# Latents' input moved to GpSimd's queue, the opening in the order of the transfers, and the latents' Fourier tiles inside the context's q/k/v tiles

### Which function is being tuned?

```python
sh1, sc1, g1, sh2, sc2, g2 = split(silu(cond) @ w_ada[l] + b_ada[l], 6)   # one for context, one for latents
h = x * (1 + sc1) + sh1                       # modulate
f, q, k, v = split(h @ w_in, [512, 1024, 1152])
q, k = rms_norm_head(q, q_g), rms_norm_head(k, k_g)
# latents only: q, k rotated by the 2-D rope, cached keys and values appended
attn = block_attention(q, k, v)
out = concat([fourier_mix(f), attn]) @ w_out  # fourier_mix: real part of fft2 over tokens and 64 channels
x = layer_norm(ALPHA * x + g1 * out)
# then conv_ffn, and a second layer with a gated conv mixer and conv_ffn
```

### Which lines change?

The latents' input is no longer loaded by SyncE but by GpSimd's queue, behind the second q/k/v weight slice, its last two channel slices into the memory of `rstd_sb` and `nmr_sb`. The Fourier weights are loaded between the slices of `w_ada`. Each slice of `w_ada` gets its bias and scale by itself, the context's slices are modulated as soon as theirs is there, and TensorE adds their share to six open Fourier tiles. The latents are modulated in steps 2 and 3 of `qkv_pass`, and their Fourier tiles are made in steps 4 to 7, two in each, through one bank. The later slices of `w_ada` are used in other steps, and the tables are loaded later.

```diff
--- before.py
+++ after.py
@@ -94,7 +94,11 @@
             pass
 
 
-MOD_ACT = (2, 4, 7)
+MOD_ACT = (2, 5)
+MOD_ACT_1 = {1: 2, 4: 3}
+MOD_DVE_1 = {2: (0, 2), 3: (3, 5, 6, 7)}
+SCALE_IN = (2, 3, 3, 3, 4, 4, 4, 5)
+F1_AT = {4: (0, 1), 5: (2, 3), 6: (4, 5), 7: (6, 7)}
 MIXED = (("tr", 1, 7), ("q16k", 1, 7), ("rt", 1, 7), ("nv", 6), ("nv", 7))
 ENGINES = ["pe_done", "act_done", "dve_done", "pool_done"]
 NSLOT = 5
@@ -108,8 +112,9 @@
 
 def load_order():
 
-    order = [(("ada", 0, s), ("ada", 0, s)) for s in range(6)]
-    order += [(("f", k), ("f", 1, 7)) for k in range(2)]
+    first = [(("ada", 0, s), ("ada", 0, s)) for s in range(6)]
+    f = [(("f", k), ("f", 1, 7)) for k in range(2)]
+    order = first[0:3] + f[0:1] + first[3:5] + f[1:2] + first[5:6]
     order += [(("qkv", k), ("qkv", 1, 7)) for k in range(2)]
     order += [(("ada", 0, s), ("ada", 0, s)) for s in range(6, 16)]
 
@@ -151,8 +156,8 @@
     return slot, before
 
 
-ADA_AT = {2: 6, 4: 7, 6: 8}
-ADA_AT.update({8 + i: 9 + i for i in range(7)})
+ADA_AT = {3: 6, 6: 7}
+ADA_AT.update({8 + i: 8 + i for i in range(8)})
 UNITS = 96
 ADA1_AT = {6: 0, 14: 1, 22: 2, 30: 3, 38: 4, 46: 5, 52: 6, 56: 7, 60: 8, 62: 9, 64: 10, 68: 11, 72: 12, 74: 13, 78: 14,
            85: 15}
@@ -281,10 +286,13 @@
     qT.append(carve(XB, 4096).rearrange("p (j t) -> p j t", t=T))
     kT.append(carve(XB, 2 * KT).rearrange("p (k t) -> p k t", t=KT))
     va.append(carve(XB, 12 * 132).rearrange("p (i k n) -> p i k n", k=2, n=66))
+    assert o <= 12288
+    o = 12288
     pT0 = carve(XB, 4096)
     pT = [pT0[:, i * 1024:(i + 1) * 1024] for i in range(4)]
     GP = pT0.rearrange("p (c s q n) -> p c s q n", s=2, q=4, n=128)
     assert o <= 2 * 8 * T
+    xin1 = [xs_[1][:, c, :] for c in range(6)] + [rstd_sb, nmr_sb]
     dftc = RSTD[:, :].bitcast(BF16).rearrange("p (s n) -> p s n", n=512)
     o = 0
     q32 = [carve(CONVR, 640).rearrange("p (h d) -> p h d", d=64) for _ in range(2)]
@@ -336,7 +344,7 @@
 
 
     names = list(ENGINES) + ["vec_in", "cbf_in", "rope_in", "dftp_in", "dftc_in", "dfts_in", "ck_in", "cv_in"]
-    names += ["x%d%d_in" % (h, c) for h in range(2) for c in range(8)]
+    names += ["x%d%d_in" % (h, c) for h in range(2) for c in range(8)] + ["xin%d_in" % c for c in range(8)]
     names += ["y%d%d_out" % (h, c) for h in range(2) for c in range(8)]
     names += ["y1%dh_out" % c for c in range(8)]
     names += ["nk%d_out" % i for i in range(2)] + ["nv%d_out" % i for i in range(2)]
@@ -386,16 +394,34 @@
                              start=start and jj == 0 and k == 0, stop=k == 7, skip_group_check=True)
             ins.then_inc(*C.inc("pe_done", "ada", l, s))
 
-        def f_pass(h):
-            for i in range(8):
-                b = i % 4
-                claim([b], ("fS", h, i))
+        def f_step(h, i, k, b):
+
+            pe.wait_ge("w", "f", k // 4)
+            pe.wait_ge("md", h, k)
+            w = wslot("f", k // 4)[:, 512 * (k % 4):512 * (k % 4) + 512]
+            ins = mm(bank(b), hh[h][:, k, i * 128:(i + 1) * 128], w, start=k == 0, stop=k == 7)
+            if k == 7:
+                ins.then_inc(*C.inc("pe_done", "f", h, i))
+
+        def f_tile(h, i, b):
+
+            claim([b], ("fS", h, i))
+            for k in range(8):
+                f_step(h, i, k, b)
+
+        def opening():
+
+            for i in range(6):
+                claim([i], ("fS", 0, i))
+            for s in range(6):
+                claim([6 + s % 2], ("modraw", 0, s))
+                ada_mms(0, s, bank(6 + s % 2)[:, 0:6], True)
                 for k in range(8):
-                    pe.wait_ge("w", "f", k // 4)
-                    pe.wait_ge("md", h, k)
-                    w = wslot("f", k // 4)[:, 512 * (k % 4):512 * (k % 4) + 512]
-                    ins = mm(bank(b), hh[h][:, k, i * 128:(i + 1) * 128], w, start=k == 0, stop=k == 7)
-                ins.then_inc(*C.inc("pe_done", "f", h, i))
+                    if SCALE_IN[k] == s:
+                        for i in range(6):
+                            f_step(0, i, k, i)
+            f_tile(0, 6, 6)
+            f_tile(0, 7, 7)
 
         def transposes(h, i):
             b = 4 + i % 2
@@ -425,7 +451,7 @@
         def dft_prompt(n):
 
             sq, c0 = n // 2, 2 * (n % 2)
-            b = 6 + n % 2
+            b = 6
             claim([b], ("Gb", 0, n))
             pe.wait_ge("dftp")
             for cc in range(2):
@@ -482,6 +508,8 @@
                     dft_channels(0, i // 2, i % 2, 7)
                 if g > 1:
                     transposes((g - 2) // 8, (g - 2) % 8)
+                for n in F1_AT.get(g, ()):
+                    f_tile(1, n, 7)
             for c in range(4):
                 dft_channels(1, c, 0, 2 * (c % 2))
                 dft_channels(1, c, 1, 2 * (c % 2) + 1)
@@ -768,11 +796,7 @@
                     ins.then_inc(*C.inc("pe_done", "up", l, h, c, part))
                     mean_owed()
 
-        for s in range(6):
-            claim([s % 4], ("modraw", 0, s))
-            ada_mms(0, s, bank(s % 4)[:, 0:6], True)
-        f_pass(0)
-        f_pass(1)
+        opening()
         qkv_pass()
         attention_prompt()
         attention_sample()
@@ -804,10 +828,16 @@
         def activate(out, in_, func, scale=1.0, bias=0.0):
             return act.e.activation(out=out, in_=in_, func=func, scale=scale, bias=bias)
 
-        def f_pass(h):
-            for i in range(8):
-                act.wait_ge("f", h, i)
-                activate(fS[h][:, i, :], bank(i % 4), AF.Copy).then_inc(*C.inc("act_done", "fS", h, i))
+        def f_copy(h, i, b):
+            act.wait_ge("f", h, i)
+            activate(fS[h][:, i, :], bank(b), AF.Copy).then_inc(*C.inc("act_done", "fS", h, i))
+
+        def modulate(h, c, x):
+
+            act.wait_ge("x", h, c)
+            act.wait_ge("a1s", SCALE_IN[c])
+            activate(hh[h][:, c, :], x, AF.Identity, scale=dvs(0, h, A1S, c),
+                     bias=mod[:, 0, 2 * c + h:2 * c + h + 1]).then_inc(*C.inc("act_done", "md", h, c))
 
         def root(h, i):
             p = i % 2
@@ -859,16 +889,18 @@
         def qkv_pass():
             for g in range(16):
                 h, i = divmod(g, 8)
-                if g == 0:
-                    for c in range(8):
-                        act.wait_ge("md", 1, c)
+                for c, at in MOD_ACT_1.items():
+                    if at == g:
+                        modulate(1, c, xin1[c])
                 qkv_tile(g)
                 act.wait_ge("G", h, i)
                 if h == 0:
                     sq, c0 = i // 2, 2 * (i % 2)
                     activate(GP[:, c0:c0 + 2, :, sq, :],
-                             bank(6 + i % 2).rearrange("p (c s n) -> p c s n", s=2, n=128), AF.Copy).then_inc(
+                             bank(6).rearrange("p (c s n) -> p c s n", s=2, n=128), AF.Copy).then_inc(
                         *C.inc("act_done", "Gb", 0, i))
+                    for n in F1_AT.get(g, ()):
+                        f_copy(1, n, 7)
                 else:
                     activate(GS[:, i // 2, i % 2, :], bank(6), AF.Copy).then_inc(*C.inc("act_done", "Gb", 1, i))
                     fold_prompt(i // 2, i % 2)
@@ -1021,12 +1053,9 @@
         act.wait_ge("vec")
         activate(scT[:, :], vslice("cond"), AF.Silu).then_inc(*C.inc("act_done", "scT"))
         for c in MOD_ACT:
-            act.wait_ge("x", 0, c)
-            act.wait_ge("dv_in")
-            activate(hh[0][:, c, :], xs_[0][:, c, :], AF.Identity, scale=dvs(0, 0, A1S, c),
-                     bias=mod[:, 0, 2 * c:2 * c + 1]).then_inc(*C.inc("act_done", "md", 0, c))
-        f_pass(0)
-        f_pass(1)
+            modulate(0, c, xs_[0][:, c, :])
+        for i in range(8):
+            f_copy(0, i, i)
         qkv_pass()
         for u in range(16):
             exponential(0, u)
@@ -1089,22 +1118,35 @@
                 ins = ts(dv[:, l, h, A1S, :], m[:, 8:16, h], 1.0, None, ALU.add, ALU.bypass)
             ins.then_inc(*C.inc("dve_done", "dv_a", l))
 
-        def modulation_in():
+        def modulation_in(s):
+
+            m = mod[:, 0, 6 * s:6 * s + 6].rearrange("p (j c) -> p j c", c=2)
+            dve.wait_ge("ada", 0, s)
+            tt(m, bank(6 + s % 2)[:, 0:6].rearrange("p (j c) -> p j c", c=2),
+               vslice("bada", 3 * s, 3).unsqueeze(2).broadcast_to([128, 3, 2]), ALU.add).then_inc(
+                *C.inc("dve_done", "modraw", 0, s))
+            chunks = [c for c in range(8) if SCALE_IN[c] == s]
+            if chunks:
+                dve.wait_ge("modraw", 0, s)
+                j = 8 + chunks[0] - 3 * s
+                for h in range(2):
+                    ins = ts(dv[:, 0, h, A1S, chunks[0]:chunks[-1] + 1], m[:, j:j + len(chunks), h], 1.0, None,
+                             ALU.add, ALU.bypass)
+                ins.then_inc(*C.inc("dve_done", "a1s", s))
+
+        def modulate(h, c, x):
+            dve.wait_ge("a1s", SCALE_IN[c])
+            dve.wait_ge("x", h, c)
```

(66 more changed lines are left out.)

### What did one profiled run look like?

How to read it: one execution, slowest core, us unless ns; L and a number is a source line. 1 busy time by engine, 2 the same in 40 slices (tenths; PEclk the granted TensorE clock), 3 DMA queues, 4 the chain that set the end, 5 groups by cost and what they waited for, 6 DMA issues and landing times.

```text
span 1546.6 us, 21824 instructions; the slowest of 8 cores (1541.8 to 1546.6 us)
## 1 busy us (share of the span) xinstructions
PE 1427.4 (92%) x8144; PEld 668.7 (43%) x8144; DVE 1044.5 (68%) x1078; ACT 656.7 (42%) x724; POOL 482.2 (31%) x379
## 2 busy tenths in 40 slices
PE   0577979899999999999999999999999999999994
PEld 0234544454444444444444444444444444444442
DVE  0126863377877777999723876977998525999547
ACT  0234478884444332555411433324555313444323
POOL 1013712212443623344422004004444322344431
PEclk9989999969999999999999999999999999999997
DMA  9965527796444543444544425434444533555693
GB/s 184 221 165 101 105 36 111 109 158 153 80 76 74 94 84 55 69 82 74 102 77 82 76 41 103 75 55 69 82 70 84 97 65 63 113 111 114 110 172 109
DMA packets 39767, 150.77 MB, mean 97 GB/s; under 512 B 5360, under 2 KB 7920, under 8 KB 39408
## 3 DMA queue, kind: packets, MB, share of 16 engines
q0 software_dynamic: 29584, 124.14, 47.5%
q1 hardware_dynamic: 10080, 25.24, 5.2%
HBM read 264.05 MB, written 9.44 MB: 177 GB/s over the span
## 4 chain that ended last, share of the span: by engine, by line
PE 84%; DVE 5%; DMA 3%; ACT 3%; SPq 3%; issue 2%; DVEq 0%; ACTq 0%
PE psall L376 84%; DMA x<-xT 3%; SPq L1642 3%; DVE convr L1051 2%; ACT x L805 1%; ACT convr L805 1%; DVE convr L1160 1%; DVE x L1051 1%; DVE convr L1060 0%; PE psall L664 0%; DVE x L1054 0%; DVE h L1060 0%; DVE actr L1051 0%; DVE x L1060 0%; DVE actr L1060 0%
## 5 line engine op out<-in xcount | busy, mean ns | idle before, releaser
L376 PE MATMUL psall<-h,slot 128*128 128x512 bf16 x3840 | 843.7, 380 | 1.7 <-DVE x L1054 1.7
L376 PEld LDWEIGHTS psall<-h,slot 128*128 128x128 bf16 x3840 | 373.4, 98 | 446.5 <-issue 6.8
L1054 DVE SCALAR_TENSOR_TENSOR convr<-psall,vec,convr 128x1023 f32<-128x1023 f32 (+1 forms) x352 | 447.1, 1279 | 70.1 <-ACT convr L805 51.1
L376 PE MATMUL psall<-actr,slot 128*128 128x512 bf16 x1664 | 360.8, 379 | 2.4 <-DVE x L1054 2.4
L805 ACT ACTIVATE convr<-psall,vec 128x1024 f32<-128x1024 f32 x176 | 196.1, 1114 | 296.5 <-POOL actr L1538 170.7
L376 PEld LDWEIGHTS psall<-actr,slot 128*128 128x128 bf16 x1664 | 162.7, 98 | 199.2 <-issue 3.4
L1054 DVE SCALAR_TENSOR_TENSOR x<-psall,dv,x 128x1024 f32<-128x1024 f32 (+1 forms) x80 | 85.1, 1068 | 210.6 <-PE psall L376 210.5
L1538 POOL TENSOR_TENSOR actr<-convr 128x1024 bf16<-128x1024 f32 x88 | 208.4, 2369 | 9.6 <-ACT convr L805 5.9
L805 ACT ACTIVATE convr<-x 128x1024 f32<-128x1024 f32 (+1 forms) x72 | 69.2, 962 | 275.7 <-DVE x L1054 267.4
L1529 POOL DMA_DIRECT2D slot<-w_up x88 | 50.9, 578 | 385.1 <-PE psall L376 378.8
L1051 DVE TENSOR_TENSOR x<-x,rstd 128x1024 f32<-128x1024 f32 (+1 forms) x144 | 168.0, 1173 | 3.6
(11 more groups left out here) (76 smaller groups left out, 661.9 us busy)
## 6 DMA issues: line engine op xcount, KB each, us to landing
slot<-w_up POOLq DMA_DIRECT2D x88, 512.0 KB, 5.2
slot<-w_down POOLq DMA_DIRECT2D x40, 704.0 KB, 7.1
slot<-w_ada POOLq DMA_DIRECT2D x32, 768.0 KB, 10.1
x<-xT SPq DMA_DIRECT2D x24, 512.0 KB, 29.9
slot<-w_conv POOLq DMA_DIRECT2D x16, 768.0 KB, 7.6
slot<-w_out POOLq DMA_DIRECT2D x16, 512.0 KB, 5.2
yT<-x SPq DMA_DIRECT2D x8, 512.0 KB, 2.7
yT<-x SPq DMA_DIRECT2D x16, 256.0 KB, 2.0
```

The costliest lines, as they stand in the source:

```text
L376: return pe.e.matmul(*a, **k)
L1054: return dve.e.scalar_tensor_tensor(out=out, in0=in0, scalar=scalar, in1=in1, op0=op0, op1=op1)
```

### How long did it take before?

| | before |
|---|---|
| median of 3 runs | 1547.34 us |
| the profiled execution | 1548.18 us, span of its slowest core 1546.6 us |
| TensorE busy | 1427.4 us (92%) |
| VectorE, ScalarE, GpSimd busy | 1044.5, 656.7, 482.2 us |
| granted TensorE clock, 60 to 70, 80 to 90, 90 to 100 us | 1.00, 0.50, 0.89 |
| TensorE busy, 0 to 50 us | 4.68 us |
| TensorE busy, 130 to 150 us | 15.95 us |
| share of the DMA engines busy, 10 to 80 us, by stretches of 10 us | 0.98 to 1.04 |

### What was expected?

Bound in the first 150 us: transfers, then TensorE's latents' Fourier tiles. First tile 38.5 us earlier, less 17 (13, 2 and 2), leaves 21.5: 1547.3 - 21.5, about 1526 us. Range 1516 to 1536 us; faster 0.93.

### Did it help?

New time over old: 0.9935, so faster.

The changed kernel takes 1538.75 us (median of 5 runs), against 1547.34 us before. The ratio (1535.98, 1537.31 and 1538.75 us against 1547.16 to 1547.94 us) is 0.9935, with a 95% interval of 0.9919 to 0.9951: about 10 us less, or 0.65%. Forecast were 1526 us, about 21 us less.

The account below looks back on a forecast made before the run.

Parts of the forecast that it names:

- The first tile at 66 us, 38.5 us earlier: Start of the q/k/v pass: weights 44 us, other transfers 17 us, with the start 63 us; first tile read about 66 us.
- Fourier tiles in the steps, 13 us, and the modulation, 2 us: Four q/k/v tiles with two Fourier tiles each: step 8.8 us for 5.7, 13 us; latents' modulation on VectorE some 2 us.
- A wait of 2 us for the first late slice of the modulation weights: Fourth q/k/v tile: slice stands behind the latents' input, 15 us after 63 us; TensorE may wait 2 us.
- No wait after that: Rest of the q/k/v pass: no further wait counted; 17 of the 38.5 us come back in all.
- The shift reaches the end: Behind the q/k/v stage: TensorE is busy nearly throughout, so the 21.5 us shift should reach the end.
- The clock, as rival: Opening: scattered matmuls get half clock, one part of the strongest way to no gain, 1551 us together; slower 0.04.
- the forecast's strongest way to no gain: Latents' input past 88 us, modulation slice past 95 us, tiles stand still, half clock: 1551 us; slower 0.04.
- Bytes ahead on another queue: Ahead of the last q/k/v weight slice: 7.3 MB of weights, 44 us, plus 4.8 MB of the rest, 17 us.

### Why the forecast had the direction and missed the size

**What made the kernel faster.** The latents' Fourier tiles no longer stand in front of the first q/k/v tile, so that TensorE enters the q/k/v pass when the context's modulation slices and the q/k/v weights have landed, and not when the latents' input has landed and been multiplied. With the latents' modulation and those tiles put back in a block and everything else of the change kept, the first tile was read at 97.3 us and the ratio to the kernel before was 0.9991; with them in the later steps it is read at 67.6 us and the ratio is 0.9935. Which of the two queues carries the latents' input matters little by itself, and its place in the order matters: on SyncE's queue behind the prompt's transform table the first tile came at 70.2 us and the ratio was 0.9945, but in front of that table TensorE stood 10.2 us for the table and the kernel was slower than the one before, 1.0049.

**Why not more.** Of 34.0 us gained at the first tile (medians of the cores), 21.0 us are given back in the q/k/v pass. It has 16 steps, one for each tile; "step 2" is the time from ScalarE's read of the tile of step 2 to that of step 3.

- *The first tile at 66 us, 38.5 us earlier.* The moment was right: 67.6 us. The reason was right only in part: the forecast let the last q/k/v weight slice, at 63 us, set it. That slice landed at 65.2 us on core 4, and TensorE came to it at about the same time, from the context's last Fourier matmuls behind the sixth slice of modulation weights; five cores waited for it, by 0.2 to 1.9 us, and three did not. The forecast had no term for that second path, so that the moment came out is in part luck. It was subtracted from the kernel before's slowest core, 104.39 us, where the median of its cores is 101.6 us; the gain was 34.0 us, 4.5 less.
- *Fourier tiles in the steps, 13 us, and the modulation, 2 us.* Right in kind and 3.8 us too dear (0.6 us of it by rounding: four steps of 8.8 in place of 5.7 us are 12.4 us, not 13): steps 4 to 7 took 34.2 us against 23.2 us, 8.55 us each where 8.8 was forecast, with the modulation in it (step 4, right behind the four modulations on VectorE, took 9.4 us and step 5 took 8.5 us), and step 3 grew by 0.2 us only.
- *A wait of 2 us for the first late slice of the modulation weights.* Of what comes back this term was most mis-sized: step 2 grew by 6.2 us. On core 4 the slice was issued at 57.6 us, behind 4.2 MB, and landed 25.1 us later, at 82.7 us; TensorE stood 5.2 us for it and then ran part of the next tile at 1.2 GHz, for 1.9 us more. The forecast had the latents' input there at 78 us, and the last of it did land at 78.5 us, but the forecast counted no time for the slice itself, which landed 4.2 us behind it (0.79 MB at the forecast's 6.0 us per MB are 4.7 us, by estimate).
- *No wait after that.* This step failed. The Fourier weights now hold two of five slots until step 7, so the slices of modulation weights for steps 9 to 11 are issued in one burst at 125.6 us; step 8 took 10.8 us against 7.1 us, 7.7 to 11.8 us by core. With the Fourier tiles done one step earlier it was 7.1 us on every core, so the slot is the cause; the ratio stayed (0.9928), as steps 4 to 7 grew by 3.0 us.
- *The shift reaches the end.* It did: 13.0 us at the start of attention, 15.0 us in the median span. But the time is the slowest core's: the slowest span lies 4.1 us above the median span now and lay 1.3 us above it before. That leaves 12.2 us in the profiled execution, and 10 us in the ratio. The waits in the pass account for little of this: the slowest core now, core 4, started attention only 1.1 us behind the median core and took 1346.6 us from there to its end, where the cores' median is 1343.9 us. Before, these times lay from 1342.8 to 1347.0 us, and the core that started attention last took 1344.1 us. Why a core is slow there stays open.

In numbers: 21.5 forecast, less 4.5 (start), less 4.2 (first slice), less 3.7 (later slices), plus 3.8 (Fourier and modulation) gives 12.9, and 13.0 was measured at the start of attention.

**What one wait hid.** The forecast put the stores on SyncE's queue at nothing. Taking the wait for the first late slice away, by multiplying weights that were there already, which makes its modulation values wrong, did not help: step 2 fell to 5.6 us and step 4 rose to 15.9 us (ratio 0.9926), because ScalarE then stood 4.8 to 6.7 us on six of the eight cores for a 64 KB store of values. On the two cores without that wait step 4 took 9.3 us. That store is issued behind two tables of together 1.5 MB on SyncE's queue, which the change had moved there. With the tables two and three steps later as well, the ratio was 0.9883, about 8 us better than the changed kernel. So two faults of the new schedule, each of some 6 us, lie over each other, and the trace of the changed kernel shows only the first (at most 0.95 us of the second, on one core). Taking away the wait for the slice of step 9 by the same means, on top, only passed it on: step 9 grew from 6.4 to 10.1 us, and the ratio stayed at 0.9883.

**The clock, as rival.** On core 4 the granted clock was 0.63 from 80 to 90 us, around and behind TensorE's wait of 5.2 us, and in the kernels without that wait step 2 was 5.6 us at once. So the lower level was a consequence of the wait here, worth 1.9 us, and not a cause of its own. It also fell in the opening, as the forecast's strongest way to no gain had it: 0.83 to 0.86 from 50 to 80 us on this core, where TensorE stood idle for 0.6 to 1.9 us in several places. There 38 matmuls in front of the first read took 9.20 us, where at the rate of 16 in 2.76 us they would take 6.6 us, by estimate. Little of this reached the time: the last q/k/v weight slice landed at 65.2 us and the 12 matmuls that need it take 1.9 us, so that at full clock the first tile could have been done at about 67.1 us, by estimate, in place of 68.0 us. The rest of that way to no gain did not come: the latents' input was to cost 6 us per MB on the weights' queue and to land past 88 us, but it landed at 78.5 us, 13.3 us behind the last q/k/v weight slice for 4.2 MB, and neither VectorE nor ScalarE waited for it on any core.

**Bytes ahead on another queue.** The forecast added up all bytes ahead of the weights, on both queues, and came out close: 63 us against 65.2 us on core 4. Putting the latents' 4.2 MB back on SyncE's queue, right behind the context's input, should have added 14 us by that sum; it added 5 us. This fits two queues that share the engines' time, so that what stands on the other queue is only partly ahead; how they are shared was not measured by itself. The Trainium skill, page "DMA: Bandwidth & Descriptors", section "Queues, rings and completion order", says that each DMA engine goes round-robin between the queues that have work for it, a packet at a time; by that rule the weights would not wait for all of the input on the other queue, and the 5 us in place of 14 agree with it. What stands ahead on the *same* queue weighs more: the table behind the latents' input was issued at 56 us in place of 8 us and came 10.2 us late for TensorE, and the 64 KB store behind 1.5 MB landed 13.8 us after its issue, against 1.7 us for the quickest of these stores.

What stays open: whether a schedule that has neither the slice's nor the store's wait and keeps the modulation right reaches 0.988, and what the tables two and three steps later do alone. The runs reached it with other weights multiplied in place of the first late slice, not with that slice loaded in another place.

### What carries over to other kernels?

When a transfer is moved back to let another forward, ask of everything behind it on its new queue, small stores above all, who waits for it and when: a 64 KB store behind 1.5 MB of tables held ScalarE for up to 6.7 us. Weights kept longer in a shared ring of slots delay not their own readers but those of the loads that wanted the slot. And a wait seen in a trace may cover another of the same length, so it is priced by taking it away on the chip, not by its length in the trace.

### What did the runs show that was not expected?

- The rest of the pass keeps its pace whatever comes before it: steps 10 to 14 took 30.0 us together in all ten kernels (medians of the cores). Nearly all losses and gains lie in the steps before.
- Two Fourier tiles add 2.1 to 2.7 us to a step of 5.8 us (steps 5 to 7 of the changed kernel took 7.9 to 8.5 us), three add 4.8 to 5.4 us (10.6 and 11.2 us). The third costs more than each of the first two, so packing them to free the slots a step earlier made steps 4 to 7 3.0 us longer, most of the 3.7 us that the freed slots gave.
- The wait for the modulation weights of step 9 split the cores of the changed kernel into two sorts, 7.7 to 8.4 us and 10.5 to 11.8 us for step 8, although each core runs the same program on the same sizes. Why a core falls into one or the other was not tried.
